# The last two tiles of an FFN's second product by token halves, with a fourth room for weights

### What does this kernel compute?

```python
D_MODEL, SEQ, DEPTH, D_FF = 1024, 512, 2, 2816

def rms_norm(x, g):
    y = x * lax.rsqrt(jnp.mean(x * x, axis=-1, keepdims=True) + EPS)
    return y * g

for l in range(DEPTH):
    h = rms_norm(x, ln_pre_mix[l])
    m = hybrid_mixer(h, w_in[l], ...)         # four attention branches, gates, w_out
    x = x + rms_norm(m, ln_post_mix[l])
    h = rms_norm(x, ln_pre_ffn[l])
    gu = h @ ffn_w_gu[l]
    f = (jax.nn.silu(gu[..., :D_FF]) * gu[..., D_FF:]) @ ffn_w_down[l]
    x = x + rms_norm(f, ln_post_ffn[l])
```

### What does the change do?

Tiles 6 and 7 of the second FFN product both go by token halves, in the order 6 and 7 for half 0, then 6 and 7 for half 1. The last weight piece (second part of tile 7) gets a room of its own, in the memory of the attention values, and so is loaded as soon as the activations are complete and three pieces back are split. GpSimd reports every column quarter, and TensorE waits for quarters in the last two tiles and in the latent product. The statistics and the residual of both halves move accordingly.

```diff
-DOWN_TILES = [(d, slice(0, S)) for d in range(KD - 1)] + [(KD - 1, half) for half in HALVES]
+DOWN_TILES = [(d, slice(0, S)) for d in range(KD - 2)] + [(d, half) for half in HALVES for d in (KD - 2, KD - 1)]
+LAST_PIECE = NP_ - 1
...
+    extra_raw = sb("extra_raw", [P, 1408], F32, V)
+    extra_lo = sb("extra_lo", [P, 1408], F32R, V)
+    extra_hi = sb("extra_hi", [P, 1408], F32R, V + 5632)
...
-                    sp.wait_ge(main_done, at(l, N_MAIN, DOWNM0 + int(name[4]) + (int(name[4]) == KD - 1) + 2))
+                    sp.wait_ge(main_done, at(l, N_MAIN, DOWNM0 + int(name[4]) + 2 * (int(name[4]) >= KD - 2) + 2))
...
+                    slot = n % SLOTS
+                    if n == LAST_PIECE:
+
+                        sp.wait_ge(lo_done, at(l, N_SPLIT, ACT0 + KF))
+                        sp.wait_ge(piece_split, at(l, QUARTERS * NP_, QUARTERS * (LAST_PIECE - SLOTS + 1)))
+                        sp.dma_start(extra_raw[:, :], stream[l * NP_ + n, :, 0:size]).then_inc(piece_in[slot], 16)
+                        continue
                     if n >= SLOTS:
                         wait_freed(l, n - SLOTS)
+                    elif l and n == SLOTS - 1:
+                        sp.wait_ge(piece_split, l * QUARTERS * NP_)
+                        wait_freed(l - 1, LAST_PIECE - SLOTS)
                     elif l:
                         wait_freed(l - 1, NP_ + n - SLOTS)
...
-                        e = pool.tensor_tensor(w_lo[:, slot, part], raw[:, slot, part], w_hi[:, slot, part].bitcast(F32), ALU.subtract)
-                e.then_inc(piece_split, 1)
+                        pool.tensor_tensor(low[:, part], whole[:, part], high[:, part].bitcast(F32), ALU.subtract).then_inc(piece_split, 1)
...
             def wait_piece(l, n):
-                pe.wait_ge(piece_split, at(l, NP_, n + 1))
+                wait_quarter(l, n, QUARTERS - 1)
+
+            def wait_quarter(l, n, q):
+                pe.wait_ge(piece_split, at(l, QUARTERS * NP_, QUARTERS * n + q + 1))
...
                     if l and half:
-                        spread(l - 1, "post_ffn", 1)
                         pe.wait_ge(kept_done, l * N_KEPT)
                     for k in range(KD):
-                        if half == 0 and k % 4 == 0:
-                            wait_piece(l, PIECE[f"Dlat{k // 4}"])
+                        if half == 0:
+                            wait_quarter(l, k // 4, k % 4)
...
-                        if l and half == 0 and k == 1:
+                        if l and half == 0 and k == 0:
                             mean_square(l - 1, "post_ffn", 1)
+                        if l and half == 0 and k == 4:
+                            spread(l - 1, "post_ffn", 1)
...
-                    if m < KD:
+                    if m < KD - 2:
                         wait_piece(l, PIECE[f"down{d}{s}"])
...
+                        if m in (KD - 2, KD - 1) and k in (0, 2, 5, 8):
+                            wait_quarter(l, PIECE[f"down{d}{s}"], (0, 2, 5, 8).index(k))
+                        high, low = (extra_hi, extra_lo) if (d, s) == (KD - 1, 1) else (w_hi[:, slot, :], w_lo[:, slot, :])
...
-                    if m < KD:
+                    if m != KD:
                         down_part(m, 0)
                     else:
                         down_part(m, 0, range(4))
                         mean_square(l, "post_ffn", 0)
...
-                        if half == 0 and d == 2:
-                            keep(l, "post_ffn", KD)
+                        if half == 0 and d in (4, KD - 1):
+                            keep(l, "post_ffn", KD + d // (KD - 1))
...
-                    if half == 0 and name == "post_ffn" and d == 4:
-                        token_factor(l, name, 1)
+                    if half == 0 and name == "post_ffn" and d == 5:
+                        sum_square(l, name, KD)
...
                     residual(l, "post_ffn", 0, l + 1, main)
+                    token_factor(l, "post_ffn", 1)
                     residual(l, "post_ffn", 1, l + 1, main)
```

More of the change, by code:

```diff
@@ L136 @@
 N_KEPT = len(OUT_TILES) + len(DOWN_TILES)
-SUMMED = [("post_mix", m) for m in range(len(OUT_TILES)) if m not in (KD - 1, len(OUT_TILES) - 1)] + [("post_ffn", m) for m in range(KD - 1)]
+SUMMED = [("post_mix", m) for m in range(len(OUT_TILES)) if m not in (KD - 1, len(OUT_TILES) - 1)] + [("post_ffn", m) for m in range(len(DOWN_TILES)) if m not in (KD - 1, len(DOWN_TILES) - 1)]
 SUMMED_AT = {n: i for i, n in enumerate(SUMMED)}
@@ L533, in wait_freed @@
                 else:
-                    sp.wait_ge(main_done, at(l, N_MAIN, DOWNM0 + int(name[4]) + (int(name[4]) == KD - 1) + 2))
+                    sp.wait_ge(main_done, at(l, N_MAIN, DOWNM0 + int(name[4]) + 2 * (int(name[4]) >= KD - 2) + 2))
             for l in range(L):
                 for n, (name, size) in enumerate(PIECES):
+                    slot = n % SLOTS
[4 more added lines that the diff above has]
+                        continue
                     if n >= SLOTS:
                         wait_freed(l, n - SLOTS)
+                    elif l and n == SLOTS - 1:
+                        sp.wait_ge(piece_split, l * QUARTERS * NP_)
+                        wait_freed(l - 1, LAST_PIECE - SLOTS)
                     elif l:
                         wait_freed(l - 1, NP_ + n - SLOTS)
-                    slot = n % SLOTS
                     sp.dma_start(raw[:, slot, 0:size], stream[l * NP_ + n, :, 0:size]).then_inc(piece_in[slot], 16)
@@ L569, in split @@
                 width = size // QUARTERS
+                whole, high, low = raw[:, slot, :], w_hi[:, slot, :], w_lo[:, slot, :]
+                if n == LAST_PIECE:
+                    whole, high, low = extra_raw, extra_hi, extra_lo
                 parts = [slice(width * q, width * q + width) for q in range(QUARTERS)]
@@ L572, in split @@
                     if q < QUARTERS:
-                        pool.tensor_scalar(w_hi[:, slot, parts[q]], raw[:, slot, parts[q]], 1.0, 0.0, ALU.mult, ALU.add).then_inc(piece_hi, 1)
+                        pool.tensor_scalar(high[:, parts[q]], whole[:, parts[q]], 1.0, 0.0, ALU.mult, ALU.add).then_inc(piece_hi, 1)
                     if q:
@@ L1127, in down_part @@
                             wait_split(l, ("act", kk))
-                        mm = three(work[m % 2][:, cols], w_hi[:, slot, P * k:P * k + P], w_lo[:, slot, P * k:P * k + P],
+                        if m in (KD - 2, KD - 1) and k in (0, 2, 5, 8):
+                            wait_quarter(l, PIECE[f"down{d}{s}"], (0, 2, 5, 8).index(k))
+                        high, low = (extra_hi, extra_lo) if (d, s) == (KD - 1, 1) else (w_hi[:, slot, :], w_lo[:, slot, :])
+                        mm = three(work[m % 2][:, cols], high[:, P * k:P * k + P], low[:, P * k:P * k + P],
                                    act_hi[:, kk, cols], act_lo[:, kk, cols], kk == 0, kk == KF - 1)
-                    if ks[-1] == KH - 1 and (s or m != KD - 1):
+                    if ks[-1] == KH - 1 and (s or m not in (KD - 2, KD - 1)):
                         mm.then_inc(main_done if s else down_half, 1)
@@ L1435, in _ @@
                     keep(l, "post_ffn", KD)
+                    keep(l, "post_ffn", KD + 1)
                     for i, d in enumerate(range(0, LAST_GROUP, 2)):
@@ L1595, in last_output @@
                 cols = HALVES[half]
-                dve.wait_ge(kept_done, l * N_KEPT + len(OUT_TILES) + KD + half)
+                dve.wait_ge(kept_done, l * N_KEPT + len(OUT_TILES) + KD + 2 * half)
                 r = view(factor(l, "post_ffn", half), [[0, LAST_GROUP], [1, S // 2]])
@@ L1974, in _ @@
                     last_output(l, 0)
+                    sum_square(l, "post_ffn", KD)
                     token_factor(l, "post_ffn", 1)
```

### What did one profiled run look like?

The page is one execution under the profiler, slowest core; times in us unless marked ns, Lnnn a source line. Parts: engine busy times, 40 slices in busy tenths (PEclk is TensorE's granted clock), DMA queues, the critical chain, the costliest instruction groups (busy, mean ns, idle before and its releaser), DMA issues. The chain is left out here.

```text
span 1683.4 us, 22074 instructions
## 1 busy us (share of the span) xinstructions
PE 1656.7 (98%) x8582; PEld 1401.9 (83%) x8582; DVE 827.3 (49%) x1488; ACT 462.6 (27%) x1063; POOL 1091.3 (65%) x1211
## 2 busy tenths in 40 slices
PE   7999999999999999999999999999999999999997
PEld 6888898878898888888987888988789988888886
DVE  6654658655466444400266546676563564443002
ACT  3451513434251111100155415134343411111000
POOL 8635557553769777677685365664455897776774
PEclk9999999999999999999999999999999999999998
DMA  5213222122222222222242131222212222222222
GB/s 208 85 51 113 86 78 79 73 76 73 78 100 89 90 98 101 84 91 99 96 140 76 50 115 62 100 76 76 75 51 100 93 88 96 100 100 77 104 88 83
DMA packets 27335, 151.40 MB, mean 90 GB/s; under 512 B 3483, under 2 KB 6811, under 8 KB 13376
## 3 DMA queue, kind: packets, MB, share of 16 engines
q1 hardware_dynamic: 22928, 140.70, 23.2%
q10 hardware_dynamic: 4304, 9.30, 1.8%
HBM read 147.88 MB, written 4.70 MB: 91 GB/s over the span
## 5 line engine op out<-in xcount | busy, mean ns | idle before, releaser
L573 POOL TENSOR_SCALAR w_hi<-raw 128x512 fp32r<-128x512 f32 (+3 forms) x576 | 365.5, 643 | 567.5 <-DMA raw<-stream 567.5
L577 POOL TENSOR_TENSOR w_lo<-raw,w_hi 128x512 fp32r<-128x512 f32 (+3 forms) x576 | 706.8, 1238 | 0.0
L625 PE MATMUL work<-h_hi,w_hi 128*128 128x512 f32 (+1 forms) x576 | 218.5, 379 | 1.4 <-DVE h_lo L1471 1.1
L626 PE MATMUL work<-h_lo,w_hi 128*128 128x512 f32 (+1 forms) x576 | 217.3, 377 | 0.0
L627 PE MATMUL work<-h_hi,w_lo 128*128 128x512 f32 (+1 forms) x576 | 217.3, 377 | 0.0
L762 PE MATMUL main<-h_lo,w_hi 128*128 128x512 f32 x512 | 207.5, 405 | 0.0
L762 PE MATMUL main<-h_hi,w_hi 128*128 128x512 f32 x512 | 205.9, 402 | 0.0
L762 PE MATMUL main<-h_hi,w_lo 128*128 128x512 f32 x512 | 204.6, 400 | 0.0
L625 PE MATMUL work<-act_hi,w_hi 128*128 128x512 f32 (+1 forms) x396 | 145.0, 366 | 0.0
L626 PE MATMUL work<-act_lo,w_hi 128*128 128x512 f32 (+1 forms) x396 | 144.7, 365 | 0.0
L627 PE MATMUL work<-act_hi,w_lo 128*128 128x512 f32 (+1 forms) x396 | 144.7, 365 | 0.0
(11 more groups left out here) (367 smaller groups left out, 3239.5 us busy)
## 6 DMA issues: line engine op xcount, KB each, us to landing
raw<-stream SPq DMA_DIRECT2D x106, 1024.0 KB, 4.8
raw<-stream SPq DMA_DIRECT2D x32, 704.0 KB, 3.9
raw<-stream SPq DMA_DIRECT2D x4, 832.0 KB, 4.5
x<-x_in ACTq DMA_DIRECT2D x4, 512.0 KB, 11.9
t_line<-t_first ACTq DMA_DIRECT2D x2, 1024.0 KB
rpb<-rpb_line ACTq DMA_DIRECT2D x32, 64.0 KB, 3.0
bias_b<-t_line ACTq DMA_DIRECT2D x2, 768.0 KB, 4.6
out<-x SPq DMA_DIRECT2D x6, 256.0 KB, 2.2
```

Of the source, the lines that this page charges most:

```text
L573: pool.tensor_scalar(w_hi[:, slot, parts[q]], raw[:, slot, parts[q]], 1.0, 0.0, ALU.mult, ALU.add).then_inc(piece_hi, 1)
L577: e = pool.tensor_tensor(w_lo[:, slot, part], raw[:, slot, part], w_hi[:, slot, part].bitcast(F32), ALU.subtract)
L625: pe.matmul(dst, a_hi, b_hi, start=first, stop=False, **kw)
L626: pe.matmul(dst, a_hi, b_lo, start=False, stop=False, **kw)
```

### How fast was the old version?

| | |
|---|---|
| median of 3 runs | 1685.01 us (1684.35 to 1686.7) |
| profiled execution, its own time | 1685.22 us |
| its span | 1683.4 us |
| TensorE matmuls busy | 1656.7 us, 98% |
| TensorE weight loads busy (beside the matmuls) | 1401.9 us, 83% |
| GpSimd busy | 1091.3 us, 65% |
| VectorE busy | 827.3 us, 49% |
| ScalarE busy | 462.6 us, 27% |
| DMA | 151.40 MB, mean 90 GB/s |

### What was expected?

The prediction took TensorE, busy nearly all the span, as the limit. It summed 3.9 us at the seam and 1.5 in the last layer to some 5.5 us slower: 1690.5 us, range 1686.5 to 1693.5.

### Faster or slower?

Change in run time: +0.6%.

The changed kernel takes 1695.11 us (median of 4 runs, 1694.01 to 1696.12) against 1684.88 us before: ratio 1.006, 95% interval 1.0047 to 1.0072, so 10.2 us slower. The profiled executions span 1692.9 and 1683.4 us, 9.5 us apart.

What follows compares the result with a forecast made beforehand.

Steps and rivals of the forecast that it cites:

- main mechanism: Seam between the layers: next layer's first weights load later, GpSimd's chain moves back, TensorE waits idle for input statistics, 3.9 us.
- the clock: Seam, TensorE's idle time: a clock that falls there was given little in the sum of some 5.5 us.
- two other terms: Input statistics at the seam 3.9 us later, and added matmul work with an early reach for the last piece, 1.5 us.
- The late chain: Seam, GpSimd: first weights land at 837.9, next piece's split starts at 844.1, input statistics come 3.9 us later, about 869.9.
- The added work: Last two tiles, each layer: tile 6 in halves 0.9 us more, last weight piece reached about 0.6 us early, 1.5 together.
- The gain that was promised: Seam: TensorE's wait for the residual's low parts, 2.6 us, is removed because half 0 is normalised a pass earlier.

### Why was the prediction right on the mechanism and too low on the time?

The change made the kernel 10.2 us slower (1695.11 against 1684.88 us, ratio 1.0047 to 1.0072). The forecast was 5.5 us slower, 1690.5 with a range to 1693.5. Its direction and its main mechanism hold; the clock was left out of its sum, and two other terms were a little too small.

**The main cause.** It lies at the seam between the two layers. Tile 6 in halves keeps its second weight piece in use until three of four half passes are done. That piece's slot takes the next layer's first weights, so these were issued at 834.42 instead of 823.04 us. GpSimd stood idle for 15 us and then had three splits and two sums of squares in a row, which ended at 870.5 instead of 865.6. TensorE, which needs the sums for the input statistics, had nothing to do for 7.3 us, and its clock was at half behind that. The statistics came 4.7 us later than before, and the half clock cost 3.4 us more. With one of those adds per token half instead of seven the changed kernel took 1684.0 us; the same cut in the kernel before left it at 1684.9 us, so it is not that the sums cost something anywhere. With the fourth room and the quarter waits, but tile 6 whole, the kernel took 1685.37 us, no different from before (ratio 0.9995 to 1.0013).

**The late chain: right.** The prediction had the first weights landing at 837.9, the next piece's split at 844.1 and the statistics 3.9 us later than before. Measured were 838.83, 845.04 and 4.7 us. Of that, 0.4 was there in front of the seam; about 0.5 more comes from the pass of tile 7's first half, which waits for quarters of the last weight piece: it was taken to lose 0.6 us by that and took 9.04 us instead of 7.92 (from 816.38 to 825.42).

**The clock: the step that failed.** The prediction closed its sum "with little for a clock that falls in the idle time". The stall was priced only by how late its end came. But the profile shows the granted clock at half, 1.2 instead of 2.4 GHz, from within the stall to about 878 us, 7 us after TensorE went back to work: 21 matmuls in 871 to 878 us. The 15 matmuls between the statistics and the next transposes took 7.79 us instead of 4.41, which is 3.4 us. With 30 matmuls put into the idle time the clock stayed at 1.00, 35 matmuls went into the same 7 us, the transposes came 4.41 us after the statistics again, and the kernel took 1691.44 us, 3.7 us less, although the statistics were as late. By the end of the second layer's tile 5 the profiled executions of the changed kernel and the kernel before were 2.9 us further apart than at the statistics; 0.45 was made up over the 770 us between, and no run shows what by.

The Trainium skill, TensorE: Matmul & The Clock Gate, in its section on HAM oscillation, says of a matmul loop that waits for data again and again that each wait throttles the clock, and that the penalty is half of the throttled time. The trace agrees for this single stall: TensorE worked from 870.6 to about 877.9 us at half clock, by the page's rule an estimated loss of 3.6 us, and 3.4 was measured behind the stall and 3.7 came back in the kernel's time.

**The added work: a little low.** The prediction took 1.5 us in each layer, 0.9 for the halves and 0.6 for the last piece's quarters. In the last layer the halves do cost 0.9 (two passes of 7.92 against 14.96 us), but the pass in which TensorE waits for the quarters was 1.4 us longer than the half pass ahead of it, 9.32 against 7.92. VectorE's last scaling then starts 9.6 us later than before (1685.26 against 1675.62), 2.0 us more than the 7.6 at the end of tile 5; the way from the last pass to it was 0.25 us shorter than before.

**The gain that was promised: there, and useless.** The wait of 2.6 us for the residual's low parts did go, and TensorE had done all that stands ahead of the statistics about 2.6 us earlier than before (its wait begins at 863.3, against 865.9). With the sums cut short, the statistics ran at 862.59 us; how much of that reaches the kernel's time is not clear of the noise (1684.0 us, a ratio of 0.9985 to 1.0004 to the kernel before). In the changed kernel the gain only made the stall longer: TensorE came 2.6 us earlier to a result that came 4.7 us later, which is the 7.3 us.

The sum as measured, by the two profiled executions: 4.7 (statistics) + 2.9 (the clock's 3.4, less what was made up behind it) + 2.0 (last layer) = 9.6 us, against 9.5 us between the spans.

### What carries over to other kernels?

When an output tile is cut so that its weights are used again later, follow the slot that they hold to the next load, and from there to the engine that works on that load, down to the last result which the busiest engine takes from it: here the halving of one tile of 15 us moved that result by more than 4 us. Where TensorE will stand idle for several microseconds, price the stall twice, once for how late its end comes and once for the work that may follow it at half clock: here 4.7 us and 3.4 us.

### What did the runs show of the hardware that was not expected?

After 7.3 us without work TensorE ran at half clock for about 7 us of dense matmuls, 0.43 us from one 512-token matmul to the next instead of 0.23:

```profile
873.32 0.63 PE L780 MATMUL main<-h_hi,w_hi 128*128 128x512 f32 x1
873.74 0.63 PE L780 MATMUL main<-h_lo,w_hi 128*128 128x512 f32 x1
```

The half clock need not show in the time. The kernel before also had a stretch of it (granted clock 0.72 from 854 to 860 us), behind a wait for VectorE's low parts. The same kernel with the shortened sums had the same wait and ran that stretch at 1.00. First the kernel before, its wait and its stretch:

```profile
854.16 0.43 PE L625 MATMUL work<-w_hi,h_hi 128*128 128x416 f32 x1 [2.62 <-DVE h_lo L1471]
```

```profile
854.00:860.00 6.00, 5.84 (x23) 5.68 (x24) 5.05 (x14) 4.97 (x14) 5.14 (x8) 0.72 0.02 4
```

The same kernel with the shortened sums: the wait, the input statistics and the stretch:

```profile
855.13 0.43 PE L628 MATMUL work<-w_hi,h_hi 128*128 128x416 f32 x1 [2.62 <-DVE h_lo L1474]
...
866.90 0.95 PE L739 MATMUL turn<-const,sum_f 128*128 128x1 f32 x8
```

```profile
854.00:860.00 6.00, 4.87 (x22) 3.98 (x23) 4.95 (x12) 5.47 (x14) 2.13 (x3) 1.00 0.00 0
```

The second execution is 1.0 us later here, so its window holds about 1 us of the wait. From the end of the wait to the statistics both take 11.8 us (854.16 to 865.94, and 855.13 to 866.90). VectorE sets the pace there: in both its low parts come mostly 1.37 us apart (in the kernel before from 853.53, 854.90, 856.27 us on), so TensorE at full clock waits for the next one, and TensorE at half clock catches up before the statistics. No run changed the clock there alone.
